# First norm of a decoder block on 8 cores: xn turned by DMA transposes instead of by TensorE

**Profile.** The page is one execution under the profiler, slowest core; times in us unless marked ns, Lnnn a source line. Parts: engine busy times, 40 slices in busy tenths (PEclk is TensorE's granted clock), DMA queues, the critical chain, the costliest instruction groups (busy, mean ns, idle before and its releaser), DMA issues.

```text
span 4335.2 us, 56871 instructions; the slowest of 8 cores (4298.3 to 4335.2 us)
## 1 busy us (share of the span) xinstructions
PE 3853.0 (89%) x20744; PEld 1874.8 (43%) x20744; DVE 1761.3 (41%) x2794; ACT 1178.4 (27%) x2110; POOL 165.3 (4%) x316
## 2 busy tenths in 40 slices
PE   6778876959677479999989999999999999999999
PEld 4455553424233234444434444444444444444444
DVE  4667666242524411111113345555555555211222
ACT  4244434021130201111102244444444444100111
POOL 0000000000000000000000000000000000101000
PEclk9899985979898789999999999999999999999999
DMA  7365565202011134332337523333342332677452
GB/s 207 62 103 96 100 100 102 68 20 40 20 30 30 30 92 78 59 59 39 64 82 204 162 58 64 60 63 64 61 103 61 64 64 56 132 239 164 164 189 85
DMA packets 356446, 382.97 MB, mean 88 GB/s; under 512 B 289616, under 2 KB 290128, under 8 KB 340432
## 3 DMA queue, kind: packets, MB, share of 16 engines
q1 hardware_dynamic: 311248, 247.20, 20.8%
q0 software_dynamic: 44928, 132.14, 18.2%
HBM read 378.23 MB, written 89.13 MB: 108 GB/s over the span
## 4 chain that ended last, share of the span: by engine, by line
PE 81%; DVE 8%; DMA 3%; ACT 3%; issue 3%; SPq 1%; DVEq 0%; ACTq 0%; POOLq 0%
PE ps L390 53%; PE ps L731 14%; PE ps L653 5%; PE ps L410 4%; PE ps L406 2%; DVE m_bm L1094 1%; DVE r_nrm L1240 1%; PE ps L457 1%; PE ps L438 1%; ACT m_E L826 1%; DVE r_W L1228 1%; DMA o_mgt<-scr_mg 1%; ACT r_Wb L864 1%; DVE r_tmp L1244 1%; DMA m_P<-m_R 1%
## 5 line engine op out<-in xcount | busy, mean ns | idle before, releaser
L390 PE MATMUL ps<-h2T,wring 128*128 128x512 bf16 x5632 | 1215.9, 379 | 0.0
L390 PE MATMUL ps<-hT,wring 128*128 128x512 bf16 x4096 | 911.5, 384 | 196.6 <-DVE r_kT L1248 95.1
L390 PEld LDWEIGHTS ps<-h2T,wring 128*128 128x128 bf16 x5632 | 551.0, 98 | 664.3
L390 PEld LDWEIGHTS ps<-hT,wring 128*128 128x128 bf16 x4096 | 403.1, 99 | 698.1 <-issue 229.2
L731 PE MATMUL ps<-d_wd,d_gtt 128*128 128x512 bf16 x2816 | 607.9, 379 | 0.0
L731 PEld LDWEIGHTS ps<-d_wd,d_gtt 128*128 128x128 bf16 x2816 | 275.5, 98 | 332.2
L1316 DVE SCALAR_TENSOR_TENSOR f_yb<-f_ub,f_convw,f_yb 128x512 f32<-128x512 f32 x352 | 264.4, 751 | 340.3 <-ACT f_yb L936 321.2
L1316 DVE SCALAR_TENSOR_TENSOR f_ya<-f_ua,f_convw,f_ya 128x512 f32<-128x512 f32 x352 | 264.4, 751 | 239.2 <-ACT f_ya L936 220.5
L1268 DVE TENSOR_TENSOR g_sg<-ps,g_sg 128x512 f32<-128x512 f32 x128 | 82.5, 686 | 598.9 <-PE ps L390 598.9
L826 ACT ACTIVATE m_E<-ps,m_bias 128x256 bf16<-128x256 f32 (+1 forms) x576 | 216.7, 471 | 251.8 <-DVE m_bias L1114 237.2
L410 PE MATMUL ps<-hT,wring 128*128 128x512 bf16 x1024 | 275.5, 400 | 3.8 <-DVE m_R L1022 3.8
(11 more groups left out here) (121 smaller groups left out, 2892.8 us busy)
## 6 DMA issues: line engine op xcount, KB each, us to landing
wring<-w_in POOLq DMA_DIRECT2D x88, 512.0 KB, 7.1
wring<-w_ffn_up POOLq DMA_DIRECT2D x88, 512.0 KB, 7.0
e_xr<-scr_x SPq DMA_DIRECT2D x32, 1024.0 KB, 7.2
scr_gt<-f_g SPq DMA_DIRECT2D x44, 512.0 KB, 3.8
d_wd<-w_ffn_down POOLq DMA_DIRECT2D x88, 256.0 KB, 8.8
d_gtt<-scr_gt SPq DMA_DIRECT2D x32, 704.0 KB, 9.6
p_xt<-x SPq DMA_DIRECT2D x16, 1024.0 KB, 12.3
o_xb<-x SPq DMA_DIRECT2D x16, 1024.0 KB, 6.3
```

The lines of the kernel that those rows point to most:

```text
L390: mm = pe.matmul(k.ps[bank][:, :], wt[:, kc, :], acts[:, kc, j * 512:(j + 1) * 512], start=(kc == 0), stop=(kc == nk - 1))
```

**Old kernel.**

- median of 3 runs: 4567.74 us (4335.03 to 4999.64)
- the profiled execution's own time: 4336.22 us
- its span on the slowest core: 4335.2 us (cores: 4298.3 to 4335.2)
- TensorE matmul busy: 3853.0 us, 89%
- VectorE, ScalarE busy: 1761.3 us, 1178.4 us
- busy tenths of the first two slices of 108 us: PE: 6, 7
- the same: DVE: 4, 6
- the same: ACT: 4, 2
- the same: TensorE clock granted, tenths: 9, 8
- the same: DMA engines, tenths: 7, 3
- the same: GB/s: 207, 62

**Computes.**

```python
def rmsnorm(x, w):
    xf = x.astype(jnp.float32)
    y = xf * lax.rsqrt(jnp.mean(xf * xf, axis=-1, keepdims=True) + EPS)
    return (y * w.astype(jnp.float32)).astype(x.dtype)
...
        h = rmsnorm(x, attn_norm_w[l])          # (2048 tokens, 2048) on each core
        proj = h @ w_in[l]                      # 2048 x 11264
        rq, rk, rv, rg, mq, mk, mv, g_ret, g_moba = jnp.split(proj, split_at, axis=-1)
        ... retention (4 heads of 256), MoBA block-sparse attention (8 heads of 128),
        ... gates, w_out, second norm, causal-conv gated MLP, final norm
```

**Patch.** TensorE's transposes of the first norm and the copies into `hT` are gone. SyncE issues one DMA transpose for each token tile, from `p_xn` to `hT`, after the load of the tile four further on. The square and the scaling of a tile now wait for the landing of the transpose of two tiles before. TensorE does the start units alone, in the same order, and waits before each group of six for its last two tiles. The lists of tables for the attention stage are loaded after the last transpose, as they were after the last load of x.

```diff
-def pe_norm_tile(pe, k, t):
-    xn = k.tile[f"p_xn{t % 2}"]
-    pe.wait_ge(*k.dve_out.at("p_xn", t))
-    for half in range(2):
-        bank = 2 + 2 * (t % 2) + half
-        pv = k.ps[bank][:].bitcast(BF16)
-        if t >= 2:
-            pe.wait_ge(*(k.dve_out if half else k.act_out).at("p_hT", t - 2, half))
-        for c8 in range(8):
-            c = half * 8 + c8
-            mm = pe.transpose(pv[:, c8 * 128:(c8 + 1) * 128], xn[:, c * 128:(c + 1) * 128], k.tile["ident"][:])
-        mm.then_inc(*k.psum_full.mark("p_tr", t, half))
...
 def pe_norm(pe, k):
 
     pe.wait_ge(*k.const_in.at("ident"))
-    done = 0
-    for s in range(20):
-        if s < NT:
-            pe_norm_tile(pe, k, s)
-        while done < 24 and 2 * done < 3 * (s - 3):
-            what, h, j = START_UNITS[done]
-            if done % 6 == 0:
-                pe.wait_ge(*k.act_out.at("p_hT", 4 * j + 3, 0))
-                pe.wait_ge(*k.dve_out.at("p_hT", 4 * j + 3, 1))
-            for part in range(8):
-                pe_unit(pe, k, START_UNITS[done], part)
-            done += 1
-    for unit in START_UNITS[24:]:
-        for part in range(8):
+    for n, unit in enumerate(START_UNITS):
+        if n % 6 == 0 and n < 24:
+            pe.wait_ge(*k.ht_in[0].at(4 * unit[2] + 2))
+            pe.wait_ge(*k.ht_in[1].at(4 * unit[2] + 3))
+        for part in range(1 if unit[0] == "bs" else 8):
             pe_unit(pe, k, unit, part)
...
 def act_norm(act, k):
...
             if s >= 2:
-                act.wait_ge(*k.psum_full.at("p_tr", s - 2, 1))
+                act.wait_ge(*k.ht_in[s % 2].at(s - 2))
             act_rms(act, k, "p", s, T[f"p_xt{s % 4}"], T[f"p_xn{s % 2}"])
-        if 1 <= s <= NT:
-            out, pv = norm_evict(k, s - 1, 0)
-            act.wait_ge(*k.psum_full.at("p_tr", s - 1, 0))
-            act.activation(out=out, in_=pv, func=AF.Copy).then_inc(*k.act_out.mark("p_hT", s - 1, 0))
...
 def dve_norm(dve, k):
...
             if s >= 2:
-                dve.wait_ge(*k.psum_full.at("p_tr", s - 2, 1))
+                dve.wait_ge(*k.ht_in[s % 2].at(s - 2))
             dve_rstd(dve, k, "p", s, T[f"p_xt{s % 4}"], T["p_wbc"], T[f"p_xn{s % 2}"]).then_inc(
                 *k.dve_out.mark("p_xn", s))
-        if 1 <= s <= NT:
-            out, pv = norm_evict(k, s - 1, 1)
-            dve.wait_ge(*k.psum_full.at("p_tr", s - 1, 1))
-            dve.tensor_copy(out=out, in_=pv).then_inc(*k.dve_out.mark("p_hT", s - 1, 1))
...
 def sp_norm(sp, k):
...
-    for t in range(2, NT):
-        load_x(t)
+    load_x(2)
+    load_x(3)
+    for t in range(NT):
+        if t + 4 < NT:
+            load_x(t + 4)
+        sp.wait_ge(*k.dve_out.at("p_xn", t))
+        sp.dma_start_transpose(out=k.tile["hT"][:, :, t * 128:(t + 1) * 128], in_=k.tile[f"p_xn{t % 2}"][:]).then_inc(
+            *k.ht_in[t % 2].mark(t))
```

More of the change, by code:

```diff
@@ L203, in place_signals @@
     k.moba_in = one("moba_in", 16)
+    k.ht_in = [one(f"ht_in{i}", 16) for i in range(2)]
     k.et_in = [one(f"et_in{i}", 16) for i in range(3)]
@@ L462, in pe_moba @@
     pe.wait_ge(*k.moba_in.at("all"))
-    pe.wait_ge(*k.act_out.at("p_hT", NT - 1, 0))
-    pe.wait_ge(*k.dve_out.at("p_hT", NT - 1, 1))
     pe_moba_b(pe, k, 0)
@@ L756, in act_rms, with norm_evict @@
                    bias=k.tile["epst"][:, 0:1]).then_inc(*k.act_out.mark(f"{pre}_sd", t))
-def norm_evict(k, t, half):
-    pv = k.ps[2 + 2 * (t % 2) + half][:].bitcast(BF16)
+def norm_evict(engine, k, t, half):
+    pv = k.ps[2 * (t % 2) + half][:].bitcast(BF16)
     out = k.tile["hT"][:, half * 8:(half + 1) * 8, t * 128:(t + 1) * 128]
@@ L797, in act_unit @@
         act.wait_ge(*k.dve_out.at("end", "norm"))
-        act.wait_ge(*k.psum_full.at("p_tr", NT - 1, 1))
+        act.wait_ge(*k.ht_in[0].at(NT - 2))
+        act.wait_ge(*k.ht_in[1].at(NT - 1))
     if what == "mv":
@@ L993, in dve_norm @@
             if s >= 2:
-                dve.wait_ge(*k.psum_full.at("p_tr", s - 2, 1))
+                dve.wait_ge(*k.ht_in[s % 2].at(s - 2))
             dve_rstd(dve, k, "p", s, T[f"p_xt{s % 4}"], T["p_wbc"], T[f"p_xn{s % 2}"]).then_inc(
                 *k.dve_out.mark("p_xn", s))
-        if 1 <= s <= NT:
-            out, pv = norm_evict(k, s - 1, 1)
-            dve.wait_ge(*k.psum_full.at("p_tr", s - 1, 1))
-            dve.tensor_copy(out=out, in_=pv).then_inc(*k.dve_out.mark("p_hT", s - 1, 1))
-            if s == NT:
-                k.dve_out.also("end", "norm")
+            k.dve_out.also("end", "norm")
         while done < 24 and 2 * done < 3 * (s - 4):
@@ L1139, in dve_moba @@
     dve.wait_ge(*k.act_out.at("end", "norm"))
-    dve.wait_ge(*k.psum_full.at("p_tr", NT - 1, 1))
+    dve.wait_ge(*k.ht_in[0].at(NT - 2))
+    dve.wait_ge(*k.ht_in[1].at(NT - 1))
     dve.memset(T["m_vtok2"][:, :, 128:130], 1.0).then_inc(*k.dve_out.mark("m_vone"))
```

**Outcome.** Run time went up by 0.65%.

The changed kernel is slower by 0.65%: the ratio of the times is 1.0065, with a 95% interval of 1.0041 to 1.009. The times are 4364.71 us in the median of 4 runs (4360.96 to 4950.89), against 4451.39 us for the kernel before (4334.04 to 4999.64). The medians mislead here, because two of four runs of before, and one of four of after, had a die at a lower clock; every ratio in this text leaves such runs out, and the others lie at 4334 to 4336 us before and 4361 to 4368 us after.

A forecast was written before the change was run, and what follows sets the result against it. TensorE bounds the opening stage before the change; afterwards DMA work and transpose latency delay the last six start units some 25 us, later stages keeping their length. 4336 + 26 = 4362 us, range 4325 to 4420.

The forecast's parts named there:

- what bounds the stage after the change: Opening stage: about 138 us of DMA work stand ahead of the last six start units, beginning some 25 us later.
- the freed 16 x 1.05 us of TensorE: Opening stage: transposes taken off TensorE, which alone could bring the last six units forward by some 17 us.
- 62 us of new DMA work: Opening stage: 16 tiles of 16 block transposes, at most 0.24 us a block and 3.9 us a tile, priced from the attention stage.
- the row from which the shift was counted: End of the opening stage: the last tile is transposed at 113 us and the last six units begin at 121.88 us.
- the start: First tiles of the opening stage: the pace of about 8.3 us a tile runs from the first xn at 14 us.
- The sum: Opening stage: sixteen tiles at about 8.3 us after the first xn at 14 us end near 147 us.
- the pace: Opening stage, two xn buffers: a tile costs (2.0 + 0.3 + 2.4 + 12) / 2, about 8.3 us.
- TensorE's clock: TensorE, waiting more, may lose a little by its clock, with 0.66 to 0.83 granted where it waited.

**Why the prediction was right on the way and nearly on the size, and where its steps failed.**

**The main cause of the measured outcome.** The change moved 16 tile transposes from TensorE, where each took 1.05 us at full clock, to the 16 DMA engines, whose packet time already came to 66% of the first 160 us. SyncE's queue took 61 us more of all engines there, and the share came to 94%. The last tile of hT is ready later, the first rotation starts 30.9 us later, and the kernel ends 27 us later (0.65%). That it is the crowd on the DMA engines, and not the transposes alone, is shown by taking other load away while every transpose stays: with an eighth of the x tiles 4 to 15 loaded, the first rotation came at 148.6 us (before: 147.5) and the kernel took 4338.81 us; with five of the first weight tiles cut to a sixteenth it came at 158.3 us, and the times were 4342.29 and 4346.36 us. Both cuts shorten every landing of the stage, also those of x and of the weights for which TensorE waits, so they show the crowd and not how much of the loss each wait carries. Whether transposes issued from another engine's queue would help was not tried.

**Right: what bounds the stage after the change.** The prediction said that the freed 16 x 1.05 us of TensorE would be lost behind 62 us of new DMA work. Measured were 61 us (q1 from 41.8% to 79.9% of 160 us, with about 1 MB of other loads moved out of the stretch), 3.8 us of packet time for each tile of 512 KB where 3.9 us had been forecast from the attention stage's transposes. Packet time is not time on the wall: on a stretch of 2.9 us with one transpose and no load beside it the packet time came to 133.4% of the 16 engines, at some 210 GB/s, an estimated 2.5 us for a tile. The Trainium skill, "DMA: Bandwidth & Descriptors", section "Latency and other measured facts", gives 261 GB/s for a DMA transpose, which would be an estimated 2 us for such a tile; the trace is below that with its 210 GB/s, and the measurement decides. The Trainium skill, on the same page, section "Issuing engines are not separate DMA queues", says that DMAs from any issuing engine interleave on the same 16 engines; the traces fit, as a q1 packet took 135 ns while weight loads of the other queue were under way and 40 ns in the same 18 us with the weight loads put off.

**Wrong: the row from which the shift was counted.** The prediction took the 64 matmuls at 121.88 us as the beginning of the last six units and the transposes at 113.03 us as those of the last tile. They are the unit before the last six, and the transposes of tile 14. Tile 15 is turned at 120.99 us, and the last six units begin at 125.46 us. The order of TensorE's work is to be counted from the code before a row is named.

**Wrong: the start, which is the term that was most mis-sized.** The sum let a steady pace of 8.3 us a tile begin at the first xn, at 14 us; by that, tile 2 would be turned from 31 us on. In the trace the first transpose is issued at 13.83 us and lands at 48.4 us, xn of tile 2 is only there at 53.6 us, and its transpose is issued at 54.13 us: 23 us later than the sum had it. In that stretch the queue of SyncE holds loads of x before and between the first two transposes, and the GpSimd queue has two weight loads (with a cast from f32 to bf16) under way for 19.5 to 23.9 us. With the second and later weight loads held back until tile 3 was turned, tile 0 landed after 15.3 us, but the stall came back at tiles 4 and 5 with the weights, and the time did not change (ratio to before 1.0049, interval 1.0026 to 1.0072). With each transpose issued ahead of a load of x, the first rotation came 7.4 us earlier. The longest landing on each core was 30.1 to 36.1 us in the changed kernel, 15.3 to 22.1 us with most of x left out, 14.5 to 16.8 us with the weights cut, and 15.9 to 20.5 us with the transposes first. So the stall needed three things at once: weight loads under way, full loads of x, and these loads ahead of the transposes in the queue; with any one of them away, the longest landing is about half.

**Near in number, wrong in reason: the pace.** The forecast had 8.3 us a tile, from a latency of 12 us shared by two xn buffers. Measured are 7.7 us from tile 2 to tile 15, at a median landing of 8.4 us. But a third xn buffer left the pace at 7.6 us, and the first rotation 2 us from where it was: ScalarE's wait for transposes shrank from 25.5 to 4.1 us, and its wait for TensorE's units grew from 36.4 to 59.9 us in its place. So the two buffers were not the only limit; the forecast left out that the squares stand behind the units' copies, and units behind weight loads that themselves wait for x. The pace was 7.4 us with the weights cut and 6.5 us without most of x ((121.84 - 44.15) / 12), so the full loads of x, together with the transposes, weigh most in it; how the rest divides between these waits stays open. The last five transposes of the changed kernel, four of them with no load of x behind them, were issued within 26.14 us, 5.2 us each.

**How the sum came out near.** That is partly luck, as errors cancelled. The last landing came 13 us after the forecast one (160.1 in place of 147): 23 us lost at the start, 8 won back over 13 tiles by the pace of 7.7 in place of 8.3 us, and 2 by a last landing of 5.85 us. The last six units began 35.0 us later on the slowest cores where 25 us had been forecast, as the misread row took 3.6 us off those 13. The mean of all cores lost 4 us less than the slowest ones (the first rotation comes 30.9 us later in the mean, that of the last head 29.5 us), and 3.6 us were given back between the first rotation and the end, at 27.3 us; that stands beside the forecast 26 us over 4336 us. What gives the 3.6 us back was not tried; the spans of single cores differ by 37 us before and 39 us after. TensorE's clock, from which the prediction expected a small loss, took nothing in the stage: 0.92 granted over the first 160 us before and 0.96 after, on core 5.

The windows over 0 to 160 us of core 5 show the exchange in two lines, before and then after (busy us of PE, PEld, DVE, ACT, POOL, then granted clock, DMA share, GB/s):

```profile
0.00:160.00 160.00, 117.17 (x1063) 78.80 (x1064) 73.70 (x76) 67.02 (x91) 6.67 (x16) 0.92 0.66 167
```

```profile
0.00:160.00 160.00, 71.61 (x587) 43.56 (x588) 48.20 (x47) 47.88 (x67) 3.51 (x10) 0.96 0.94 189
```

**What to carry to other kernels.**

Before work is moved from an engine to DMA, read the DMA share of that very stretch, and price the new transfers in the same unit, packet time, from transposes that the kernel already does: bytes alone would have halved the price here (8.4 MB, at the 26.68 MB that took 106 us of packet time before, are 33 us, not 61). Work out the first tiles apart from the steady state: the prefetch that fills all buffers stands ahead of the first small transfer, and whatever other queues start then shares its engines. Before a pace is put down to a count of buffers, look at what else each engine does between two tiles in its own order. When a wait is moved and the time stays, take load away instead, down to an eighth of a load that was full: that tells a crowded engine from a badly ordered queue.

**What the runs showed of the hardware that was not expected.**

- Loads of x, weight loads of the GpSimd queue and SyncE's transposes in flight together moved very little when the loads stood ahead of the transposes: 1.40 MB in 18 us (78 GB/s) on core 5 of the changed kernel, against 3.74 MB (208 GB/s) with x and transposes alone in the same 18 us, and 3.21 MB in 14 us (229 GB/s) with all three under way and each transpose issued ahead of the next load. Why that order makes the rate fall so low stays open.
- A DMA transpose of 128x2048 holds SyncE's queue for 5.6 us in the median and up to 22.8 us, where a 1 MB load takes 0.3 to 0.5 us in most cases. With most of x left out the median was 2.9 us, so it is not a fixed cost either; it grows with the loads of x under way.
- The share of DMA time in a profile is summed over packets that overlap: a single transpose with no load beside it showed 133.4% of 16 engines over 2.9 us.
